# The root of the RWKV group norm moved between merge gate evictions on ScalarE, in a hybrid DeltaNet and RWKV-7 layer

## What was changed

In the iterations with three blocks under "ry" (q = 1 and q = 2) ScalarE evicts the first of them, takes the root, and then evicts the second and the third. In q = 0 there is no such block, and the order stays. Nothing changes on the other engines.

```diff
@@ -918,8 +918,10 @@
                 if t == 2:
                     for a in range(2):
                         f(spm[:, a, :], bank[3][:, :], ACT.Copy, "seq_rhs", hold=False, scale=row_par[:, a:a + 1])
-                mg(q, "ry")
+                after_ry = MG_STEPS.get((q, "ry"), [])
+                merge_gates(after_ry[:1])
                 root(stat[:, 1, 0:8], 2 * q + 2)
+                merge_gates(after_ry[1:])
                 if t == 2:
                     for j in range(4):
                         act.wait_ge(S("z_upd"), j + 1)
```

## The computation

```
proj = (h @ p['w_in']).astype(jnp.float32)
ya, conv_new, gdn_new = _gdn_branch(proj, conv_buf, gdn_S, p)
yb, shift_new, rwkv_new = _rwkv7_branch(proj, shift_buf, rwkv_S, p)
...
# in _rwkv7_branch: y from the scan, (B, L, H_B, N_B), then the group norm
mu = jnp.mean(y, -1, keepdims=True)
var = jnp.mean(jnp.square(y - mu), -1, keepdims=True)
y = ((y - mu) * lax.rsqrt(var + GN_EPS)).reshape(B, L, D_B) * p['lnx_g'] + p['lnx_b']
y = y + (jnp.sum(rh * kh * p['r_k'], -1, keepdims=True) * vh).reshape(B, L, D_B)
return y * gate, shift_new, S
...
mg = jax.nn.sigmoid(proj[..., OFF_MERGE:])
merged = (mg[..., :D] * (ya.astype(x.dtype) @ p['p_a'])
          + mg[..., D:] * (yb.astype(x.dtype) @ p['p_b']))
```

## The kernel as it stood

| | before |
|---|---|
| median of 3 runs | 1404.48 us (1402.78 to 1404.60) |
| the profiled execution | 1401.61 us, span 1399.9 us |
| TensorE matmuls (PE) | 1215.7 us busy, 87% of the span |
| VectorE (DVE) | 479.3 us, 34% |
| ScalarE (ACT) | 228.3 us, 16% |
| HBM | 238 GB/s over the span |
| iterations q = 1 and q = 2 | end near 482 us and near 595 us of the span |

### Profiler output for the unedited kernel

One profiled execution on the slowest core, in us unless ns is written; L12 is line 12 of the kernel. 1 busy time (PEld: TensorE's weight loads), 2 busy tenths in 40 slices (PEclk: granted clock), 3 DMA queues, 4 the chain that ended last, 5 costly groups with the idle time before them and its releaser, 6 DMA issues. The chain is left out here.

```text
span 1399.9 us, 18465 instructions
## 1 busy us (share of the span) xinstructions
PE 1215.7 (87%) x7580; PEld 691.2 (49%) x7580; DVE 479.3 (34%) x1130; ACT 228.3 (16%) x447; POOL 128.6 (9%) x175
## 2 busy tenths in 40 slices
PE   5899999977898799788969999988788889788956
PEld 2455646576786587554455544434333434334322
DVE  1522358764463354222562122112111211112118
ACT  1221443222202102100011111111111111111000
POOL 6000001014000000000001111111111111111000
PEclk9998799998799899999969999999999989999988
DMA  9765511200521110064073689999999999999773
GB/s 333 225 224 204 213 61 30 61 8 2 153 63 30 60 33 2 0 245 181 0 298 145 241 328 366 424 424 423 406 412 418 406 415 391 420 394 399 267 291 129
DMA packets 94099, 319.31 MB, mean 228 GB/s; under 512 B 20694, under 2 KB 35626, under 8 KB 68284
## 3 DMA queue, kind: packets, MB, share of 16 engines
q1 hardware_dynamic: 80104, 290.10, 52.9%
q0 software_dynamic: 10944, 25.19, 4.7%
q10 hardware_dynamic: 2964, 2.80, 0.7%
HBM read 305.85 MB, written 26.87 MB: 238 GB/s over the span
## 5 line engine op out<-in xcount | busy, mean ns | idle before, releaser
L2233 PE MATMUL bank<-ring,MT 128*64 128x512 f32 (+1 forms) x608 | 212.7, 687 | 47.5 <-issue 47.5
L1659 PE MATMUL bank<-hx,ring 128*128 128x384 f32 x416 | 148.8, 521 | 2.9 <-ACT hx L732 2.2
L2233 PEld LDWEIGHTS bank<-ring,MT 128*64 128x64 f32 (+1 forms) x608 | 70.2, 164 | 149.7 <-issue 149.7
L1519 DVE SCALAR_TENSOR_TENSOR gate<-zs,slot_gate,bank 128x256 f32<-128x256 f32 x38 | 18.3, 481 | 331.2 <-ACT zs L994 331.2
L1659 PEld LDWEIGHTS bank<-hx,ring 128*128 128x128 f32 x416 | 84.2, 204 | 64.7 <-issue 14.1
L2233 PE MATMUL bank<-hx,MT 128*64 128x512 f32 (+1 forms) x208 | 96.3, 618 | 11.1 <-issue 11.1
L2233 PE MATMUL bank<-qr,MT 128*64 128x512 f32 (+1 forms) x208 | 93.5, 603 | 3.7 <-issue 3.7
L2218 PE MATMUL bank<-inv,qr 128*64 128x512 f32 (+1 forms) x304 | 94.4, 595 | 0.0
L1804 PE MATMUL bank<-hx,ring 128*128 128x384 f32 x256 | 90.0, 511 | 1.2 <-DMA ring<-in_w_in_dram 1.2
L501 POOL DMA_INDIRECT MT<-h_rows,slot_ids x38 | 38.8, 1020 | 466.8 <-PE bank L2143 444.7
L2218 PE MATMUL bank<-qr 128*64 128x512 f32 (+1 forms) x208 | 76.2, 595 | 0.6 <-ACT qr L998 0.6
(11 more groups left out here) (413 smaller groups left out, 1675.3 us busy)
## 6 DMA issues: line engine op xcount, KB each, us to landing
ring<-in_we_gate_dram SPq DMA_DIRECT2D x38, 1024.0 KB, 14.7
ring<-in_we_up_dram SPq DMA_DIRECT2D x38, 1024.0 KB, 24.8
inv<-in_we_down_dram SPq DMA_DIRECT2D x38, 1024.0 KB, 22.5
qr<-in_we_down_dram SPq DMA_DIRECT2D x26, 1024.0 KB, 20.0
ring<-in_w_ada_dram SPq DMA_DIRECT2D x12, 2048.0 KB, 14.6
ring<-in_w_in_dram SPq DMA_DIRECT2D x7, 2048.0 KB, 8.7
qr<-in_we_gate_dram SPq DMA_DIRECT2D x13, 1024.0 KB, 16.0
qr<-in_we_up_dram SPq DMA_DIRECT2D x13, 1024.0 KB, 25.9
```

Source lines behind the costliest of these rows:

```text
L1519: V.scalar_tensor_tensor(out=act_t[:, j % 2, :], in0=sil[:, j % 2, :], scalar=slot_gate[:, j % 6:j % 6 + 1], in1=gu_bank(j)[:, DE:2 * DE], ...
L1659: last = mm(bank[4 + n % 4][:, 0:T], ring[:, u, k, tok(c)], hT[:, k, :], start=(k == 0), stop=(k == KC - 1))
L2233: last = mm(two(gu_bank(j)[rows, :]), hgT[:, j % 2, k, rows], gu_w[slot][:, :, k, :], start=(k == 0), stop=(k == KC - 1))
```

## Measured

Faster: a run takes 1.2% less time than it did.

The changed kernel takes 1387.71 us (median; 1384.96 to 1391.48), the kernel before 1404.54 us on the same chip (1402.78 to 1410.37). The ratio is 0.9884, with a 95% interval of 0.9861 to 0.9907: faster by 1.2%, 16.8 us by the medians. The profiled execution took 1384.96 us, with a span of 1383.2 us.

The account below looks back on a forecast made before the run. The chain behind the group norm's root was taken to bound the kernel at the ends of q = 1 and q = 2. Gains of 6.7 + 6.2 (waits) + 4.3 + 1.5 (clock) = 18.7 us gave 1386 us, between 1381.5 and 1393.

Parts of the forecast that it names:

- 6.7 and 6.2 us: Ends of q = 1 and q = 2: gains from the last event coming at 475.68 (before 482.4) and 588.65 (before 594.88) us.
- what ends last is now the third eviction: End of q = 1: VectorE, resuming 10.3 us sooner, ends before the third gate, whose eviction ends at 475.68 us.
- The added table loads: Sigmoid table reloaded in ScalarE's idle time before the second gate; two added loads, 2.6 us if exposed.
- the clock: Behind both waits: with 0.6 us of idle it stays up, giving about 4.3 us at q = 1, 1.5 at q = 2.
- p_a is also requested earlier: At q = 2: mentioned beside the clock's gain of about 1.5 us, with no size of its own.
- All that follows hangs on this chain, the experts' loads too: After both waits: the experts' loads wait for the routing, so the gain should reach the end nearly whole.

## Looking back

### Why the prediction was right, and which term was off

**The main cause.** The kernel became faster, by 16.8 us (1404.54 to 1387.71 us), because the last thing that TensorE waits for at the end of the second and of the third tile is now the third gate eviction and no longer VectorE's work behind the group norm's root. In the changed kernel that work ends at 472.3 us at the first place, 3.7 us ahead of the eviction. TensorE's idle time fell from 7.3 us to 0.6 us at one place and from 6.8 us to 0.7 us at the other, which by the two traces moved the restarts by 6.7 and 6.1 us, 12.8 us in all. The prediction computed 6.7 and 6.2 us.

**The path.** The prediction's step "what ends last is now the third eviction" was right, and shown: with the root taken ahead of all three evictions, so sooner still, the ratio to the kernel before was 0.9889 against 0.9884, the same. With the root between the second and the third eviction VectorE's work ended last again, TensorE idled 2.2 and 1.6 us, and the ratio was only 0.9947.

**The added table loads.** The prediction put the load that brings the sigmoid's table back into ScalarE's idle time before the second block, and the trace has it there: it ends at 468.4 us, and the next eviction starts at 470.3 us, when TensorE is done with the block. It cost nothing. The prediction counted two added loads; there are three, one at the first place and two at the second. The third is at 643.0 us, ahead of the root of the layer norm, and ScalarE then still waits 18.6 us, so it cost nothing either. The Trainium skill, "ScalarE: Activation LUTs", section What ACT_TABLE_LOAD costs, puts a switch to another set at about 2.66 us, a load of 1283 ns and a drain of about 1380 ns. The load is 1283 ns here too, but no drain shows: from the end of the eviction (465.62 us) to the start of the root (466.93 us) it is 1.31 us. By the page's figure, as an estimate, the sigmoid's table would be back near 471.2 us, 0.9 us behind the second block, and the third eviction would still be on time. With the root ahead of all three evictions the first eviction came 2.6 us late, and that cost nothing.

**Both places count.** With the root moved at the first place alone the ratio was 0.9955, at the second alone 0.9939; the gains that these ratios give, 6.3 and 8.6 us, sum to 14.9 us, which is the whole within its interval.

**The term that was mis-sized: the clock.** The prediction held that with 0.6 us of idle TensorE's clock would stay up, for 4.3 and 1.5 us. At the first place it fell to half (1.2 GHz) all the same, at about the same time as before (478.4 us, before 478.3 us), only for a shorter time: 3.4 us in place of 13.7 us. The stretch behind the restart gave 2.9 us. The short low stretch does not come from the long idle: with the root left in its place and TensorE kept busy in its wait, it came all the same, 2.6 us behind the restart (2.4 us in the changed kernel). What does cause it was not isolated. At the second place the clock stayed at 1.00, and the stretch up to the first product with p_a gave 1.4 us. Then two stretches of low clock came that the prediction did not have: the last 24 us of the third tile's work ahead of its gate blocks, at 1.00 before, ran at 0.93 and took 1.6 us back, and the work behind the products with p_a took 1.7 us back. A shorter low stretch ahead of the experts (1.6 us) about made up for the second. So the clock's part up to the experts was 2.7 us, where 5.8 us were predicted, and the sum up to there 15.4 us in place of 18.7. In a second profile of the changed kernel the stretch ahead of the experts gave nothing, and the clock's part was 1.0 us. The rest of the measured difference lies in the experts' stage, which differs by itself from one execution to the next: 653 and 658 us in the two profiles of the changed kernel.

What a kept clock is worth was shown by the kernel before with products that nobody reads put into TensorE's wait and the root left where it was. Its clock behind the first wait was that of the changed kernel, 0.81 in place of 0.61, 2.9 us gained; yet its time was unchanged (ratio 1.0000, 0.9983 to 1.0017), as 1.6 us went again in the 24 us ahead of the third tile's gate blocks and 3.4 us behind the products with p_a. The Trainium skill, "TensorE: Matmul & The Clock Gate", section What's actually happening, says that the clock is set by how busy the engine has been recently; this trace agrees as to the long waits (0.50 behind 7.3 us of idle). That the clock saved at one wait is lost at another place is shown for this program only.

**p_a.** The prediction mentioned that p_a is also requested earlier, and it was worth more than its half sentence. It is tied to the end of VectorE's work, which moved by 18.0 us, while TensorE's restart moved by 13.8 us. Without it the 1.4 us behind the second restart would not have come: with TensorE merely kept busy its clock was 1.00, and it then waited 2.3 us for p_a (1.4 us in the kernel before).

**Reaching the end.** "All that follows hangs on this chain, the experts' loads too" held: 15.4 us at the experts, 16.7 us at the end of the span; in the second profile of the changed kernel 13.8 us at the experts.

**How near the number is.** The gains from the two waits were computed rightly. That the whole came within 2 us of the predicted 1386 us is in part luck: measured a second time, the unaltered changed kernel took 1393.06 us against 1404.79 us (ratio 0.9900, which is 14.0 us), just past the upper end of the predicted 1381.5 to 1393 us.

**What stays open.** The 55.3 us of work behind the first products with p_a, up to the layer norm, became 1.7 us longer with both places changed but 3.4 us longer with either alone; why was not isolated. It is seen in the traces, not explained: 57.0 us in both profiles of the changed kernel and with the root ahead of all evictions, 58.7 us in the four other kernels. Mainly for this reason the two single moves net only 5.7 and 5.0 us up to the experts, and both together 15.4 and 13.8 us in two profiles. All shifts are taken against a single profile of the kernel before.

### What to carry to other kernels

Where a short operation is queued behind evictions that wait for another engine, compare the time at which its input is ready with the time at which each of them will come: a position ahead of the first one that comes later is enough, and once something else ends last, moving it further ahead brings nothing. Compute such a gain from the new last event, not from how much sooner the moved operation comes (10.3 us sooner here, 6.7 us gained). In this kernel a clock kept up at one wait brought nothing at the end, so a gain that rests on TensorE's clock alone should be counted at a small part until it is seen at the end of the program.

### What was not expected of the hardware

- The clock fell to half from 478.4 to 482 us of the changed kernel, though the last wait ahead of it was 0.6 us, and was 1.00 again from 482 us. All five profiles whose clock was 0.81 in the 9.2 us behind the restart have it, 2.3 to 2.6 us behind the restart.
- A low stretch avoided at one place came back elsewhere. In all six profiles of kernels whose clock behind the first wait was above 0.65, the 24 us before the last gate blocks of the third tile had 0.93; in the two whose first wait was left at 7.3 us (0.61 and 0.59 behind it) they had 1.00. Why is open. It is not the changed code alone: in the profile with the root moved at q = 2 only, a like stretch, 3.4 us at 0.50, came one tile earlier at the same place of the program (455.2 to 458.6 us), ahead of all that was changed, and in none of the seven other profiles.
- Profiles of kernels with the same code up to 460 us were up to 4.6 us apart there (459.7 to 464.3 us), so shifts are to be taken from a common line ahead of the change.
